# One hybrid decoder step: the last attention phase, and the start of the output phase woven into it

## Chip, cores and metric

One core of a Trainium2 chip. The metric is the device time of one execution in microseconds, as the median of several runs.

## What is computed

One layer of a decoder with two groups of heads beside each other, in fp32. All columns for queries, keys, values and gates come from one projection of the normalized input. The stick-breaking heads (`sb`) use a running sum of log probabilities from the right, the dilated heads (`dl`) a softmax with a distance penalty. Each group is normalized per head and gated, and both go through one output projection:

```python
h = rmsnorm(x, pre_w)
q_sb, k_sb, v_sb, g_sb, q_dl, k_dl, v_dl, g_dl = in_projection(h, w_in)
o_sb = stick_breaking(q_sb, k_sb, v_sb, sb_b)
o_dl = combine_by_denominator(dilated(q_dl, k_dl, v_dl, slopes))
y = concat([gated_branch(o_sb, g_sb, sb_w), gated_branch(o_dl, g_dl, dl_w)])
out = x + rmsnorm(y @ w_out, post_w)
```

This is done for a prompt of 1024 tokens and for 8 sequences of 8 new tokens (64 rows, "sample") with a cache of 256 positions in two pages of keys and values each. Width 1024, 8 heads of 64 in each group. The new keys and values and the shifted caches are outputs too.

## The kernel before

Heads go in pairs, four pairs for each group, one pair of a group per phase: eight phases. Matrix products are fp32 split into two parts (`_hi`, `_lo`) and made of three products: hi·hi, lo·hi, hi·lo. Each of the five engines runs its own list of instructions, written out by hand, and they meet at semaphores; no scheduler reorders anything.

**A phase** has 40 slots s (`NS`, two per step). In slot 2k PE transposes step k of the probabilities (T0 to T19, `turn_rows`, L808, 3 or 4 blocks of 128 columns) into one of two banks of `sc_bank`; ACT copies out the high part (`high_part`, L1111), DVE the rest (`low_part`, L1436, called low k here; the ACT copy is high k), and PE multiplies by the values one step later (`values`, L828, L829). T(k) needs the bank of the group before the last, so low(k-2). Beside that, slots hold the scores of the next rows (`score`, L793), their softening on ACT (`soften`, L1119) and rescaling on DVE (`running_sum`, L1486, L1488), and units of projection for the next phase (`project`, L711 to L713; a unit is three products over 384 or 256 + 64 tokens). Which unit goes to which slot is a table, `SHARE`.

**The last phase** (a `dl` pair, `"last"`) has only its own gate left to project: 24 units, two per slot in slots 0 to 11 (`last_units`). They go through DVE and ACT (`evacuate`, `follow`, `finish`). In slots 14, 16, ... 28 (`HIGH_AT`) ACT rounds the eight output-weight tiles (`output_weight`, L1188, `wo_raw` to `wo_hi`); POOL subtracts for `wo_lo` (L1762, two halves each), all eight one after the other, then squares half of the head outputs for the first mean (`square_chunk`, L1716). The loads of `wo_raw` overlap the projections' weights in memory and wait for the last unit. At slot 25 DVE prepares the first sample pair (`prepare`, L1569 to L1573, L1493, L1494): clears and fills `q_bd` and computes `s_bias`. At slots 29 and 32 PE turns cached keys (`turn_keys`, L835), at 34 it takes the first head mean ("M", L743).

**The output phase** has eight tiles of 128 tokens (`sample_tile`), each with 48 products of 512 columns (`output`, L933) and, between them, one sample pair: scores (L858), softening, transposes (L873), values (L890), transpose back (L897), and the turning of the next pair's keys. Tile 0 has the second head mean and waits for all eight output-weight splits and for its activations (`high` L1165, L1167 on ACT; `low` L1774, L1775 on POOL). A last tile holds the sample rows.

```python
HIGH_AT = {14 + 2 * e: e for e in range(8)}
...
    return UNITS_GATE[2 * s:2 * s + 2] + ([LAST_AT[s]] if s in LAST_AT else [])
...
            pe.wait_ge(wo_set, 8)
            for n in range(8):
                sample_tile(n)
```

## Time and profile before

| | before |
|---|---|
| runs, median (lowest to highest) | 880.16 us (879.92 to 882.42) |
| the profiled execution's time | 880.76 us |
| its span | 879.0 us |
| PE busy | 814.6 us (93%) |
| DVE busy | 568.7 us (65%) |
| ACT busy | 471.3 us (54%) |
| POOL busy | 307.6 us (35%) |
| mean granted TensorE clock | 0.978 |

A granted clock of 1 is TensorE at 2.4 GHz, 0.5 at 1.2 GHz. Busy times of engines overlap. Times in the rows below are microseconds from the start of the span. In a timeline a row is the start, the duration, the engine, the line, the operation, what it writes and reads, and the tile shape; in brackets the idle time of the engine before it and what ended that. An instruction's start is a firmer number than its end, since the engines are pipelined.

### The profile page before, as it was taken

What the parts mean: (1) busy time and instruction counts of PE and PEld (TensorE: products, weight loads), DVE (VectorE), ACT (ScalarE), POOL (GpSimd) and SP (SyncE); (2) the same over time, 40 slices, a digit from 0 to 9 for tenths busy, and PEclk for the clock granted to TensorE, in tenths of its full rate; (3) what the DMA queues carried; (4) which work ended last, traced back from release to release, by engine and by line L of the source; (5) the groups of instructions that cost most, each with busy time, mean ns of one, the idle gap of its engine ahead of it and who ended that gap; (6) DMA issues with size and microseconds to landing.
All of it is one profiled execution on the core that took longest, in us unless ns stands there. A gap on an engine that the chain in (4) does not pass through costs nothing.

```text
span 879.0 us, 16551 instructions
## 1 busy us (share of the span) xinstructions
PE 814.6 (93%) x5544; PEld 715.1 (81%) x5544; DVE 568.7 (65%) x1164; ACT 471.3 (54%) x918; POOL 307.6 (35%) x254
## 2 busy tenths in 40 slices
PE   3999999999989999996999999989979669999997
PEld 2888889999878998996889989878968556777775
DVE  5747787676678776766687776768676953323433
ACT  6516665543666655455566544566664843444432
POOL 2225554121445422315364221444600750232321
PEclk9999999999999999999999999999999779999999
DMA  8131222123311222221221212312114934767711
GB/s 284 43 104 50 43 60 78 41 50 93 102 34 46 78 66 44 81 89 58 44 81 47 76 45 79 107 40 48 51 54 118 307 118 131 215 201 230 228 72 50
DMA packets 140249, 83.15 MB, mean 95 GB/s; under 512 B 44418, under 2 KB 134274, under 8 KB 139906
## 3 DMA queue, kind: packets, MB, share of 16 engines
q1 hardware_dynamic: 138498, 69.46, 27.8%
q10 hardware_dynamic: 1664, 12.58, 4.1%
q8 instruction: 47, 0.77, 0.4%
q14 instruction: 40, 0.33, 0.1%
HBM read 64.98 MB, written 25.43 MB: 103 GB/s over the span
## 4 chain that ended last, share of the span: by engine, by line
PE 71%; issue 12%; DVE 7%; ACT 6%; POOL 3%; DMA 1%; SPq 0%; DVEq 0%; POOLq 0%; ACTq 0%
PE proj_bank L711 12%; PE proj_bank L713 11%; PE proj_bank L712 11%; PE sc_bank L933 10%; PE sc_bank L793 6%; PE sc_bank L808 5%; PE o_bank L828 3%; PE o_bank L829 3%; PE proj_bank L835 2%; PE sc_bank L743 2%; PE o_bank L890 2%; POOL w_hi L1695 1%; DVE split L1436 1%; PE sc_bank L982 1%; DVE work L1482 1%
## 5 line engine op out<-in xcount | busy, mean ns | idle before, releaser
L711 PE MATMUL proj_bank<-h_hi,w_hi 128*128 128x384 f32 (+1 forms) x768 | 279.1, 363 | 0.0
L713 PE MATMUL proj_bank<-h_hi,w_lo 128*128 128x384 f32 (+1 forms) x768 | 253.2, 330 | 0.0
L712 PE MATMUL proj_bank<-h_lo,w_hi 128*128 128x384 f32 (+1 forms) x768 | 252.6, 329 | 0.0
L1436 DVE TENSOR_TENSOR split<-sc_bank,split 128x512 fp32r<-128x512 f32 (+1 forms) x160 | 101.3, 633 | 114.9 <-ACT split L1111 111.4
L711 PEld LDWEIGHTS proj_bank<-h_hi,w_hi 128*128 128x128 f32 x768 | 146.3, 190 | 19.9 <-issue 15.9
L1721 POOL TENSOR_TENSOR work<-work 128x896 f32<-128x896 f32 (+7 forms) x64 | 94.8, 1486 | 182.1 <-DVE work L1482 182.1
L712 PEld LDWEIGHTS proj_bank<-h_lo,w_hi 128*128 128x128 f32 x768 | 146.7, 191 | 3.4 <-issue 3.4
L713 PEld LDWEIGHTS proj_bank<-h_hi,w_lo 128*128 128x128 f32 x768 | 145.7, 190 | 0.0
L1111 ACT ACTIVATE split<-sc_bank 128x512 fp32r<-128x512 f32 (+1 forms) x160 | 87.7, 549 | 100.7 <-PE sc_bank L808 100.0
L1695 POOL CAST w_hi<-w_raw 128x512 fp32r<-128x512 f32 x64 | 50.5, 788 | 162.7 <-PE proj_bank L713 133.4
L828 PE MATMUL o_bank<-split,v_st 128*128 128x256 f32 x320 | 86.3, 291 | 20.9 <-DVE split L1436 20.4
L808 PE MATMUL sc_bank<-consts,work 128*128 128x128 f32 x576 | 92.9, 280 | 12.1 <-ACT work L1132 5.9
L1482 DVE TENSOR_TENSOR_SCAN work<-work 128x896 f32<-128x896 f32 (+7 forms) x64 | 91.7, 1443 | 8.9 <-ACT work L1127 8.9
L808 PEld LDWEIGHTS sc_bank<-consts,work 128*128 128x128 f32 x576 | 72.7, 144 | 19.6 <-ACT work L1132 7.3
L1697 POOL TENSOR_TENSOR w_lo<-w_raw,w_hi 128x512 fp32r<-128x512 f32 x64 | 86.6, 1353 | 5.1
L828 PEld LDWEIGHTS o_bank<-split,v_st 128*128 128x128 f32 x320 | 61.7, 193 | 31.2 <-DVE split L1436 25.7
L829 PE MATMUL o_bank<-split,v_st 128*128 128x256 f32 x320 | 80.3, 284 | 0.0
L1125 ACT ACTIVATE work<-work 128x896 f32<-128x896 f32 (+7 forms) x64 | 43.7, 683 | 41.7 <-POOL work L1721 24.2
L829 PEld LDWEIGHTS o_bank<-split,v_st 128*128 128x128 f32 x320 | 62.0, 194 | 0.5 <-issue 0.5
L1119 ACT ACTIVATE work<-work,small 128x896 f32<-128x896 f32 (+7 forms) x64 | 49.4, 772 | 22.0 <-DVE small L1474 17.9
L933 PE MATMUL sc_bank<-wo_hi,y_lo 128*128 128x512 f32 x128 | 52.4, 410 | 0.0
L933 PE MATMUL sc_bank<-wo_hi,y_hi 128*128 128x512 f32 x128 | 52.4, 409 | 0.0
(151 smaller groups left out, 1329.7 us busy)
## 6 DMA issues: line engine op xcount, KB each, us to landing
w_raw<-in_w_in_dram SPq DMA_DIRECT2D x64, 256.0 KB, 2.9
work<-in_x_prompt_dram SPq DMA_DIRECT2D x8, 512.0 KB, 8.4
tables<-in_c_prompt_table_dram ACTq DMA_DIRECT2D x8, 512.0 KB, 3.7
out_dram<-in_cache_k_dil_dram ACTq DMA_DIRECT2D x8, 512.0 KB, 4.1
out_dram<-in_cache_v_dil_dram ACTq DMA_DIRECT2D x8, 512.0 KB, 4.0
kc<-in_cache_k_sb_dram SPq DMA_DIRECT2D x64, 64.0 KB, 1.9
vc<-in_cache_v_sb_dram SPq DMA_DIRECT2D x64, 64.0 KB
wo_raw<-in_w_out_dram SPq DMA_DIRECT2D x8, 512.0 KB, 9.9
```

Of the source, the lines that this page charges most:

```text
L711: mm(o, w_hi[s][:, k, :], h_hi[:, k, c0:c0 + n_all], start=(k == 0), stop=False)
L712: mm(o, w_hi[s][:, k, :], h_lo[:, k, c0:c0 + n_all], start=False, stop=False)
L713: last = mm(o, w_lo[s][:, k, :], h_hi[:, k, c0:c0 + n_all], start=False, stop=(k == NK - 1))
L808: last = mm(bank[:, P * x:P * x + P], work[:, ROW_OFF[h, n] + P * kb:ROW_OFF[h, n] + P * kb + P], ident, start=True, stop=True, is_transpo ...
L828: mm(o, st, a_hi[:, k % 2, at], start=(c == 0 and x == 0), stop=False, skip_group_check=True)
L829: last = mm(o, st, a_lo[:, k % 2, at], start=False, stop=(c == g and x == 1), skip_group_check=True)
L933: last = mm(sc_bank[:, 2 * b + half, :], y[:, b, e, :], w[:, e, 512 * half:512 * half + 512], start=(e == 0 and p == 0), stop=(e == 7 and ...
L1111: av(a_hi[:, k % 2, 0:n], turn_bank(name, ("T", k), odd)[:, 0:n], ACT.Copy).then_inc(high_set, 1)
L1436: ve.tensor_tensor(a_lo[:, k % 2, 0:n], turn_bank(name, ("T", k), odd)[:, 0:n], a_hi[:, k % 2, 0:n].bitcast(F32), ALU.subtract).then_inc(l ...
L1482: ve.tensor_tensor_scan(back, back, back, 0.0, ALU.add, ALU.max).then_inc(sb_sum, 1)
L1697: gp.tensor_tensor(w_lo[t % 2][:, ks, :], w_raw[:, h], w_hi[t % 2][:, ks, :].bitcast(F32), ALU.subtract)\
L1721: gp.tensor_tensor(row_tile(r), row_tile(r), sums[:, r % 2, 0:P * (ROWS[r][1] + 1)], ALU.subtract)\
```

## The change

1. The 24 gate units of the last phase are spread over slots 0 to 17, four in three slots, in place of 0 to 11.
2. The output weights are rounded on ACT in slots 20, 22, ... 34. POOL subtracts for six of them, DVE for the last two in slots 34 and 37 (`late_weight`).
3. The products of output tile 0 for the first four weight tiles, both halves, stand in slots 24, 26, ... 38 on PE (`first_output`). Their activations are loaded before the weights, rounded in slot 21, and POOL makes the remainder after its first weight tile. The rest of tile 0 is `first_tile`: four weight tiles with the sample pair's steps between.
4. Sample pair 0: preparation (`q_bd`, `s_bias`) at the start of the program, its three tensors in memory of their own, its mask loaded with the first constants; key turns in slots 28 and 30; scores in slot 33; softening, scan and shares in slots 35 to 38; the Exp after the last slot. The first head mean takes a bank of the rotation.
5. The last six rows' reciprocals go to `proj_bank` (PSUM), and the row is multiplied by that column with a TENSOR_TENSOR instead of TENSOR_SCALAR. The key turns wait for these rows.
6. SP: activations of tile 0 before the weights; the first new values and `post_row` wait for the last transposes, not the last values. POOL's second tile waits for the last gate product.

```diff
 def last_units(s):
 
-    return UNITS_GATE[2 * s:2 * s + 2] + ([LAST_AT[s]] if s in LAST_AT else [])
+    return UNITS_GATE[4 * s // 3:4 * (s + 1) // 3] + ([LAST_AT[s]] if s in LAST_AT else [])
...
-HIGH_AT = {14 + 2 * e: e for e in range(8)}
+HIGH_AT = {20 + 2 * e: e for e in range(8)}
+LAST_MEAN = 34
+FIRST_KEYS = {28: (0, 1), 30: (2, 3)}
+FIRST_OUT = {24 + 2 * x: (x // 2, x % 2) for x in range(8)}
...
+            sp.wait_ge(y_kept, 16 * 14)
+            load_y(0)
             sp.wait_ge(big_done, NBIG * 8)
             for e in range(8):
                 load_wo(e)
-            sp.wait_ge(y_kept, 16 * 14)
-            load_y(0)
             load_y(1)
...
+            def first_output(e, half):
+                if e == 0 and half == 0:
+                    pe.wait_ge(copied, NPIECES * 8)
+                    pe.wait_ge(first_lo, 1)
+                if half == 0 and e < 6:
+                    pe.wait_ge(wo_set, e + 1)
+                elif half == 0:
+                    pe.wait_ge(wo_late, e - 5)
+                if half == 0 and e == 7:
+                    pe.wait_ge(yl_set, 1)
+                for p, (y, w) in enumerate(((y_hi, wo_hi), (y_hi, wo_lo), (y_lo, wo_hi))):
+                    last = mm(sc_bank[:, half, :], y[:, 0, e, :], w[:, e, 512 * half:512 * half + 512],
+                              start=(e == 0 and p == 0), stop=(e == 7 and p == 2), skip_group_check=True)
+                if e == 7 and half == 1:
+                    last.then_inc(out_done, 1)
...
+            def first_tile():
+                def rest(e):
+                    for half in range(2):
+                        first_output(e, half)
+                rest(4)
+                sample_turn(0)
+                rest(5)
+                sample_values(0)
+                turn_keys(1, (0, 1))
+                rest(6)
+                sample_back(0)
+                small_group(2 * NPAIR + 1, "M", 1, None, None)
+                turn_keys(1, (2, 3))
+                rest(7)
+                pe.wait_ge(rooted, 4 * 8 + 3)
...
+                if isinstance(i, int) and i == NPAIR - 1 and r >= 10:
+                    share = proj_bank[:, 0, r:r + 1]
+                    ve.reciprocal(share, small[:, 8 + r % 4:9 + r % 4]).then_inc(dl_rec, 1)
+                    dve.wait_ge(dl_rec, NROWS * i + r + 1)
+                    ve.tensor_tensor(row, row, share.to_broadcast((P, P * (ROWS[r][1] + 1))), ALU.mult).then_inc(probable, 1)
+                    return
...
+            def late_weight(e):
+                dve.wait_ge(wo_hi_set, e + 1)
+                ve.tensor_tensor(wo_lo[:, e, :], wo_raw[:, e, :], wo_hi[:, e, :].bitcast(F32), ALU.subtract).then_inc(wo_late, 1)
...
-            for e in range(8):
+            for e in range(6):
                 pool.wait_ge(wo_hi_set, e + 1)
...
+                if e == 0:
+                    pool.wait_ge(first_hi, 1)
+                    gp.tensor_tensor(y_lo[:, 0, 0:7], y_in[:, 0], y_hi[:, 0, 0:7].bitcast(F32), ALU.subtract).then_inc(first_lo, 1)
             square_chunk(2 * NPAIR + 1, 0)
```

DVE around slot 24, before: rescalings (L1486, L1488), then the preparation of sample pair 0 (L1569 to L1494), then low13.

```order
L1486 RECIPROCAL small<-small 128x1 [waits dl_exp]
L1488 TENSOR_SCALAR work<-work,small 128x128 [waits dl_rec]
L1398 TENSOR_TENSOR head_t<-o_bank,head_t 64x512 [waits fold_hi]
L1569 MEMSET q_bd 128x256 [waits summed]
L1571 TENSOR_SCALAR s_bias<-bias_all,s_mask 128x4 [waits mask_in_s]
L1573 SCALAR_TENSOR_TENSOR s_bias<-bias_all,s_mask,s_bias 128x4 [waits consts_set]
L1493 COPY q_bd<-samp 64x8x8 [waits consts_set]
L1494 COPY q_bd<-samp 64x8x8
L1436 TENSOR_TENSOR split<-sc_bank,split 128x384 [waits high_set]
```

The same place now (L1552, L1554 are the rescalings, L1461 the fold, L1499 low13):

```order
L1552 RECIPROCAL proj_bank<-small 128x1 [waits dl_exp]
L1554 TENSOR_TENSOR work<-work,proj_bank 128x128 [waits dl_rec]
L1461 TENSOR_TENSOR head_t<-o_bank,head_t 64x512 [waits fold_hi]
L1499 TENSOR_TENSOR split<-sc_bank,split 128x384 [waits high_set]
L1552 RECIPROCAL proj_bank<-small 128x1 [waits dl_exp]
```

Five instructions between the fold and low13 are gone, and the rescaling has another form.

PE from the first head mean (L753 now, L743 before) on. Before:

```order
L743 MATMUL sc_bank<-mean_t,consts 128x512 [waits squared,copied]
L808 MATMUL sc_bank<-consts,work 128x128 [waits low_set,probable]
L808 MATMUL sc_bank<-consts,work 128x128 x2
L828 MATMUL o_bank<-split,v_st 128x256 [waits low_set]
L829 MATMUL o_bank<-split,v_st 128x256
```

Now (L818 are transposes, L838 and L839 values, L923 products of output tile 0):

```order
L753 MATMUL sc_bank<-mean_t,consts 128x512 [waits squared,low_set]
L923 MATMUL sc_bank<-wo_hi,y_hi 128x512
L923 MATMUL sc_bank<-wo_lo,y_hi 128x512
L923 MATMUL sc_bank<-wo_hi,y_lo 128x512
L818 MATMUL sc_bank<-consts,work 128x128 [waits low_set,probable]
L818 MATMUL sc_bank<-consts,work 128x128 x2
L838 MATMUL o_bank<-split,v_st 128x256 [waits low_set]
L839 MATMUL o_bank<-split,v_st 128x256
L838 MATMUL o_bank<-split,v_st 128x128
L839 MATMUL o_bank<-split,v_st 128x128
L923 MATMUL sc_bank<-wo_hi,y_hi 128x512 [waits wo_set]
```

Three products of the output tile stand behind the mean and after each step's values.

POOL after the last gate unit, now: the first weight tile's halves (L1841), the activations' remainder (L1845), ten more halves, and the square (L1795) that the mean waits for.

```order
L1841 TENSOR_TENSOR wo_lo<-wo_raw,wo_hi 128x512 [waits wo_hi_set,big_done]
L1841 TENSOR_TENSOR wo_lo<-wo_raw,wo_hi 128x512
L1845 TENSOR_TENSOR y_lo<-y_in,y_hi 128x896 [waits first_hi]
L1841 TENSOR_TENSOR wo_lo<-wo_raw,wo_hi 128x512 [waits wo_hi_set]
L1841 TENSOR_TENSOR wo_lo<-wo_raw,wo_hi 128x512
...
L1795 TENSOR_TENSOR mean_t<-head_t 128x512 [waits folded]
```

Before, sixteen halves stood there, then the square, and the activations' remainder (L1774) came after it.

## Rows read from the trace of the kernel before

**Rows 1.** Busy time by stretch: length, each engine's (count), granted clock, DMA share, GB/s.

```profile
657.49:680.85 23.36, 23.33 (x144) 20.56 (x145) 15.23 (x36) 11.33 (x21) 1.04 (x1) 0.95 0.40 114
680.85:708.10 27.25, 16.24 (x95) 12.79 (x93) 25.47 (x62) 20.06 (x41) 20.69 (x16) 0.74 0.84 284
680.85:744.61 63.76, 46.60 (x307) 36.12 (x304) 38.86 (x86) 36.05 (x69) 27.69 (x22) 0.81 0.58 186
```

The engines stand there in the order PE, PE weight load, DVE, ACT, POOL.

**Rows 2.** Timeline of PE: a projection unit, T6, waits, mean, tile 1.

```profile
680.41 0.31 PE L711 MATMUL proj_bank<-h_hi,w_hi 128*128 128x320 f32 x1
...
680.85 0.60 PE L808 MATMUL sc_bank<-consts,work 128*128 128x128 f32 x4
...
707.19 0.58 PE L828 MATMUL o_bank<-split,v_st 128*128 128x256 f32 x1 [5.10 <-DVE split L1436]
...
714.06 1.02 PE L743 MATMUL sc_bank<-mean_t,consts 128*128 128x512 f32 x2
...
719.34 0.39 PE L828 MATMUL o_bank<-split,v_st 128*128 128x256 f32 x1 [1.17 <-DVE split L1436]
...
744.61 0.64 PE L858 MATMUL proj_bank<-kct,q_bd 128*32 128x256 f32 x8
```

**Rows 3.** Timeline of DVE: low6, rescalings, low10, the preparation, low13.

```profile
683.66 0.69 DVE L1436 TENSOR_TENSOR split<-sc_bank,split 128x512 fp32r<-128x512 f32 x1 [1.11 <-ACT split L1111]
...
684.67 0.55 DVE L1488 TENSOR_SCALAR work<-work,small 128x640 f32<-128x640 f32 x1
...
687.35 1.30 DVE L1488 TENSOR_SCALAR work<-work,small 128x640 f32<-128x640 f32 x1
...
694.00 0.55 DVE L1436 TENSOR_TENSOR split<-sc_bank,split 128x384 fp32r<-128x384 f32 x1
...
702.27 0.27 DVE L1569 MEMSET q_bd<- 128x256 f32 x1
...
706.58 0.56 DVE L1436 TENSOR_TENSOR split<-sc_bank,split 128x384 fp32r<-128x384 f32 x1
```

**Rows 4.** Timeline of ACT: high10 and the softening of a row behind it.

```profile
692.14 0.47 ACT L1111 ACTIVATE split<-sc_bank 128x384 fp32r<-128x384 f32 x1
692.51 0.60 ACT L1119 ACTIVATE work<-work,small 128x384 f32<-128x384 f32 x1
```

**Rows 5.** The output weights' tile: duration ns min/median/max, starts; landing of its loads.

```profile
L1762 POOL TENSOR_TENSOR wo_lo<-wo_raw,wo_hi x16: 1252/1283/1520, 687.0 to 706.5; 128x512 fp32r<-128x512 f32 x16
...
L1188 ACT ACTIVATE wo_hi<-wo_raw x8: 1043/1048/1055, 685.8 to 702.6; 128x1024 fp32r<-128x1024 f32 x8
...
DMA to landing us min/median/max: 3.2/9.9/12.6
```

**Rows 6.** Timeline of POOL: the square and the activations' remainder.

```profile
712.60 1.04 POOL L1716 TENSOR_TENSOR mean_t<-head_t 128x512 f32<-128x512 f32 x1 [4.88 <-DVE head_t L1398]
719.24 2.09 POOL L1774 TENSOR_TENSOR y_lo<-y_in,y_hi 128x896 fp32r<-128x896 f32 x1 [5.60 <-ACT y_hi L1167]
```

**Rows 7.** Chain of waits through tile 0: start, duration, what.

```profile
723.95 3.71 PE sc_bank L933 x8
...
731.50 1.32 DVE es L1519 x2
...
733.58 0.65 ACT zs L1156
...
735.15 1.84 PE sc_bank L933 x8
737.00 1.85 PE o_bank L890 x48
...
739.87 1.40 PE sc_bank L933 x6
```

**Rows 8.** Timelines of DVE and POOL in an early phase: a multiply beside a square.

```profile
88.78 1.03 POOL L1716 TENSOR_TENSOR mean_t<-head_t 128x512 f32<-128x512 f32 x1
...
89.08 1.03 DVE L1382 TENSOR_TENSOR gated<-gated,turn 128x256 f32<-128x256 f32 x1
```

More of the change, by code:

```diff
@@ L206, in turn_order @@
         out += [u[0] for u in SHARE[name][s] if u and u[0][0] not in TILE]
+        if name == "last" and s == LAST_MEAN:
+            out.append(("M", 2))
     return out
@@ L377, in hymba_step @@
         wo_set = sem("wo_set")
+        wo_late = sem("wo_late")
+        first_hi = sem("first_hi")
+        first_lo = sem("first_lo")
         pages_in = sem("pages_in")
@@ L725, in bank_free @@
                     pe.wait_ge(low_set, NSTEPS * (ph - 1) + j + 1)
+                elif (what, j) == ("M", 2):
+                    pe.wait_ge(rooted, 4 * 8 + 1)
                 elif what == "TV":
@@ L732, in small_group @@
                 if name is None:
-                    if j == 0:
-                        pe.wait_ge(copied, NPIECES * 8)
-                    else:
-                        pe.wait_ge(low_set, NSTEPS * 8)
-                    out = sc_bank[:, 3 * j, :]
+                    pe.wait_ge(low_set, NSTEPS * 8)
+                    out = sc_bank[:, 3, :]
                 else:
@@ L740, in small_group @@
                     out = turn_bank(name, (kind, j), odd)
+                    if (kind, j) == ("M", 2):
+                        ph, j = 2 * NPAIR + 1, 0
                 if kind == "M":
@@ L911, in attention @@
                         values(ph, br, s // 2 - 1)
-                    if units == "last" and s in (29, 32):
-                        turn_keys(0, (0, 1) if s == 29 else (2, 3))
-                    if units == "last" and s == 34:
-                        small_group(2 * NPAIR + 1, "M", 0, None, None)
+                    if units == "last" and s in FIRST_KEYS:
+                        turn_keys(0, FIRST_KEYS[s])
+                    if units == "last" and s == 33:
+                        sample_scores(0)
+                    if units == "last" and s == LAST_MEAN:
+                        small_group(ph, "M", 2, units, units_before, 1 - br)
+                    if units == "last" and s in FIRST_OUT:
+                        first_output(*FIRST_OUT[s])
                 if first == 0:
@@ L948, in sample_tile @@
                 sample_scores(j)
-                output(b, 0, 8)
-                if n == 0:
-                    small_group(2 * NPAIR + 1, "M", 1, None, None)
-                output(b, 8, 24)
+                output(b, 0, 24)
                 if n == 7:
@@ L985, in last_output @@
                     last.then_inc(half_done, 1)
-            pe.wait_ge(wo_set, 8)
-            for n in range(8):
+            def first_tile():
[13 more added lines that the diff above has]
+                pe.wait_ge(rooted, 4 * 8 + 3)
+            first_tile()
+            for n in range(1, 8):
                 sample_tile(n)
@@ L1214, in attention @@
                         output_weight(HIGH_AT[s])
-                    if last and s in (29, 32):
-                        for g in (0, 1) if s == 29 else (2, 3):
+                    if last and s == 21:
+                        act.wait_ge(y_loaded[0], 16)
+                        av(y_hi[:, 0, 0:7], y_in[:, 0], ACT.Copy).then_inc(first_hi, 1)
+                    if last and s - 1 in FIRST_KEYS:
+                        for g in FIRST_KEYS[s - 1]:
                             copy_keys(g, proj_bank[:, g % 2, :])
-                    if last and s == 35:
-                        evacuate(2 * NPAIR + 1, 0, 0, (None, [("M", 0)]))
+                    if last and s == LAST_MEAN + 1:
+                        evacuate(2 * NPAIR + 1, 0, 0, ("last", [("M", 0)]))
+                    if last and s == 36:
+                        sample_soften(0)
                     if last and s == 38:
-                        high(0)
+                        act.wait_ge(gated_set, 17)
+                        av(y_hi[:, 0, 7], gated[:, 1, TOKENS[0] * P:TOKENS[0] * P + P], ACT.Copy).then_inc(yh_set, 1)
                     if first == 0 and s in (12, 32):
@@ L1262, in sample_tile @@
                 j = n
+                if n == 0:
+                    sample_weights(0)
+                    high(1)
+                    copy_keys(4, proj_bank[:, 0, :])
+                    copy_keys(5, proj_bank[:, 1, :])
+                    evacuate(2 * NPAIR + 1, 0, 0, (None, [("M", 1)]))
+                    copy_keys(6, proj_bank[:, 0, :])
+                    copy_keys(7, proj_bank[:, 1, :])
+                    return
                 if n < 7:
                     high(n + 1)
-                if n == 0:
-                    evacuate(2 * NPAIR + 1, 0, 0, (None, [("M", 1)]))
                 sample_soften(j)
-                if n >= 1:
-                    output_norm(n - 1)
+                output_norm(n - 1)
                 if j == 7:
```

61 lines of the change are left out of this document (35 added, 26 removed).

## Prediction

> **What bounds the kernel now.** I read the busy time by stretch first, then the timelines of TensorE (PE), VectorE (DVE), ScalarE (ACT) and GpSimd (POOL) over the last phase, then the chain of waits into the first output tile. T6 is the group of transposes at the start of slot 12 (slot s holds T(s/2)); low6 is the DVE subtraction that splits its result.
>
> In slots 0 to 11 PE is the bound: it is busy 23.33 of 23.36 us, DVE 15.23 [rows 1]. From T6 to the end of the old split work it is the other way round: DVE 25.47 of 27.25 us, PE 16.24, the granted clock 0.74 [rows 1]. One wait shows what DVE does to PE: 5.10 us before the product at 707.19 [rows 2]. Just ahead of it DVE spends 4.31 us (702.27 to 706.58) on preparing the first sample tile, with low13 queued behind [rows 3]; and its rescaling of rows is stretched: 640 columns take 0.55 us at 684.67 and 1.30 at 687.35, when POOL has begun its splits [rows 3]. After tile 0's start the chain runs through single steps: scan, Exp, transposes, products [rows 7]. The output tiles from 744.61 on [rows 2] keep order and counts, so what counts is when PE starts tile 1. I compute that time.
>
> **The change, part by part.** All legs are in the profiled execution's time, 880.76 us (0.6 above the median of 880.16).
>
> *Leg 1, T0 to T6.* Eight 256-token projection units leave slots 0 to 11. One takes 0.44 us (680.41 to T6 at 680.85 [rows 2]); PE is the bound there, so 8 x 0.44 = 3.5 us go. T0 starts the first stretch at 657.49, so T6 comes at 657.49 + 23.36 - 3.5 = 677.3. The units run again in slots 12 to 17, where PE waits 27.25 - 16.24 = 11.0 us now [rows 1]: that cover hides them, and would cost the 3.5 back if it were gone.
>
> *Leg 2, T6 to the end of the first output-weight copy (wo_hi), now in slot 20.* Low6 follows T6 by 2.8 us now (680.85 to 683.66); the gate columns ahead of it stay of that kind, I take 2.2. Low6 to low10 took 10.34 (683.66 to 694.00 [rows 3]). Out: the stretch of four rescalings, since POOL now starts after them; the widest lost 0.75 (1.30 - 0.55), I take 2.2 for the four. In: the last gate's evacuation and the second's product, four instructions of at most 0.5, less one moved out, 1.4; and a wait for ACT's Exp and Ln of that gate, nearest row 1.11 before low6 [rows 3], I take 1.3. That makes 10.9. ACT's high10 precedes low10 by 1.86 now (692.14 [rows 4], 694.00), I take 1.5; then high10 0.37, a softening 0.6 [rows 4] and the copy, 1.05 [rows 5]. The leg is 2.2 + 10.9 - 1.5 + 0.4 + 0.6 + 1.05 = 13.6; it ends at 690.9. The loads of these weights are issued at the end of slot 17, near 685 by this chain; the earliest lands in 3.2 us, the latest in 12.6 [rows 5]: 688 and, issued by 689, 702 at worst, ahead of their copies in slots 20 and 34.
>
> *Leg 3, POOL.* In its order now: six output-weight splits of two halves, 12 x 1.283 us [rows 5], the activations' remainder after the first, 2.09, then the square for the first head mean, 1.04 [rows 6]: 18.5 us, to 709.5. PE, in order, waits for this chain at slot 24 (the first output product needs the 2.09 piece, 695.6) and at slot 34 (the mean needs the square). Behind it queue T18, T19 and their values, and ACT and DVE wait for those. DVE is no longer late: low10 to low13 took 12.58 (694.00 to 706.58 [rows 3]), of which 4.31 move to the start of the program and some 3 of stretch go, because the new rescaling multiplies by a factor held in PSUM. ACT would be next, POOL last.
>
> *Leg 4, mean to tile 1.* From the mean (714.06) to the last values (719.34) it was 5.3 us [rows 2]; of the two new weight splits on DVE the first lies beside PE's wait for POOL, the second stands before low19: 1024 columns, twice low6's 0.69 [rows 3], 1.3. Then, all from [rows 7] unless said: scan and subtraction 2.1 (731.50 to 733.58), Exp and transposes 1.6 (to 735.15), six products 1.4 (739.87), values and key transposes 2.9 (737.00 to 739.87, the values 1.85 of it), six products 1.4, a short transpose back and the second mean 1.1 (the mean 1.02 [rows 2]), the other keys 1.0, six products 1.4: 12.9. With 5.3 and 1.3 the leg is 19.5; tile 1 starts at 729.0 instead of 744.61: **15.6 earlier**. The 24 products that slots 24 to 38 take up lie beside waits, so they cost nothing; without that cover, 24 x 0.23 = 5.6 (1.40 for six [rows 7]).
>
> *Small edits.* Preparing tile 0 moves to the start: nothing to 4.3 us (its price at 702.27 [rows 3]); phases like slots 0 to 11 leave DVE 8 us idle [rows 1], so I take 0.5. Loading the activations before the weights, and two loads released by the last transposes instead of the last values, are free: nobody waits for them in the rows. A granted clock at half level after the slot-34 wait: eight products took 3.71 after the wait before tile 0 (0.46 each, the 1.2 GHz level) against 0.23 at full [rows 7]. Some 4 us of PE work follow, of which 2 have slack: 0 to 4, I take 1.6.
>
> One row bears on DVE and POOL together: a two-input DVE multiply of 256 columns took 1.03 us at 89.08, beside a POOL instruction that began at 88.78, where low6 with twice the columns took 0.69 [rows 8, 3]; yet POOL's sixteen splits stayed at 1.252 to 1.520 [rows 5], so POOL itself was not held. The Trainium skill's page "SBUF — State Buffer", section "Who interferes with whom", says that a DVE instruction with two SBUF inputs contends with a POOL one that reads SBUF, and that whichever comes second is blocked until the first is done. The trace agrees for DVE's side and not, so far, for POOL's. By that rule the two late weight splits on DVE would hold POOL as well; the rule's sum would be 3.9 us later than mine.
>
> **Sum:** 880.76 - 15.6 + 0.5 + 1.6 = 867.3; less 0.6, a median of **867**.
>
> **Rivals.**
> - *Port contention on the long chain.* DVE's late splits hold POOL for 1.3 before slot 34 and are held twice themselves, 2 x 1.3: 3.9 later, **871**. For it: 1.03 at 89.08; against: POOL's steady splits. The Trainium skill's page "SBUF — State Buffer", cited above, speaks for this case.
> - *POOL starts earlier.* Leg 2 holds two values that I chose: the wait for the gate, 1.3, and DVE's backlog, which high10 need not sit out, 1.5 more. Without both POOL starts 2.8 earlier, PE idles less, and the half clock's 1.6 goes too: **862.5**. For it: ACT was busy only 20.06 of 27.25 us [rows 1]; against: the 1.11 of waiting at 683.66 [rows 3].
> - *The work moves, the end doesn't.* The program does what the diff says, but every product woven in pushes the chain on by its own wait, and tile 1 starts where it did: **880**. For it: PE's order is fixed, and three engines are near full between 680 and 709. Against: 4.3 us of DVE work leave outright.
> - *Slower: the half clock through the weave.* From T6 to 744.61 PE is busy 46.6 us at a clock of 0.81 [rows 1], 38 at full level, and 3.5 come from leg 1: 41.5. There are 744.6 - 677.3 = 67.3 us before it is late. If the waits at slots 24 and 34 drop PE to half level for a share f of that work, it takes 41.5 (1 + f): it decides at f = 0.62, and at three quarters costs 5.3, **886**. For it: 0.74 between 680 and 708; against: more work in each slot, not less.
>
> **How the numbers follow.** Chances: forecast 0.54, contention 0.18, POOL earlier 0.14, no gain 0.05, slower 0.09. A measurement tells about 0.3%, 2.6 us. Faster 0.54 + 0.18 + 0.14 = 0.86, same 0.05, slower 0.09. The low end is 858: the better case with the start (0.5) at nothing and a fifth of leg 4's 19.5 overlapped, 3.9 (its steps are taken one behind the other). The high end is 877: contention, 871, with the preparation at 4.3 instead of 0.5 and the half clock at its 4 instead of 1.6.
>
> **What would show it.** After: T6 20 us after T0; row rescalings under 0.6 us; no DVE block near slot 25; POOL's six splits continuous and the mean right behind; tile 1 about 16 us earlier; granted clock above 0.8 from T6 to tile 1 (0.81 before [rows 1]). I am wrong if the mean does not wait for POOL's square, if ACT stands before a weight copy for its load, or if tile 1's start moves by less than 8 us.

## The result, and the profile after

The changed kernel takes 869.48 us (median of 4 runs, 868.34 to 870.6), the kernel before 880.18 beside it: a ratio of 0.9873, 95% interval 0.9852 to 0.9894. The gain is small, 1.3%, but clear of the noise. The profiled execution has a span of 868.0 us (869.82 by its own time), against 879.0, so 11.0 us are to be found.

Busy time by stretch of the changed kernel answers to [rows 1], with the same columns; from T6 the stretches end at the mean (711.46) and at tile 1 (731.63), the fourth is the part of the weave that ran at half level:

```profile
658.89:679.27 20.38, 20.06 (x121) 16.95 (x121) 14.38 (x38) 9.75 (x18) 1.04 (x1) 0.94 0.46 130
679.27:711.46 32.19, 28.20 (x204) 23.83 (x202) 19.87 (x61) 25.57 (x53) 17.96 (x14) 0.84 0.74 258
679.27:731.63 52.36, 45.17 (x331) 35.94 (x330) 32.53 (x82) 36.84 (x72) 22.52 (x18) 0.90 0.63 210
692.13:702.37 10.24, 8.34 (x35) 6.85 (x33) 7.06 (x25) 8.78 (x19) 9.02 (x7) 0.50 1.05 388
```

T6 to tile 1 was 63.76 us with PE busy for 46.60 of it [rows 1]; it is 52.36 with 45.17. Of these 11.4 us, 10.0 are waiting that went (17.16 to 7.19). One stretch runs at half level, the 0.50 of the last row (1.2 GHz).

The timeline of PE answers to [rows 2] (start, duration, wait in brackets): T6, the two longest waits of the weave, the mean, the last values, tile 1, a new wait inside tile 1.

```profile
679.27 0.60 PE L818 MATMUL sc_bank<-consts,work 128*128 128x128 f32 x4
...
691.17 0.39 PE L838 MATMUL o_bank<-split,v_st 128*128 128x256 f32 x1 [1.82 <-DVE split L1499]
...
693.92 0.48 PE L803 MATMUL sc_bank<-k_hi,q_hi 64*128 64x128 f32 x2 [1.48 <-DVE small L1530]
...
711.46 1.10 PE L753 MATMUL sc_bank<-mean_t,consts 128*128 128x512 f32 x2 [0.21 <-POOL mean_t L1795]
...
717.96 0.39 PE L838 MATMUL o_bank<-split,v_st 128*128 128x256 f32 x1 [1.57 <-DVE split L1499]
...
731.63 0.64 PE L869 MATMUL proj_bank<-kct,q_bd 128*32 128x256 f32 x8 [0.35 <-ACT kct L1183]
...
740.19 0.65 PE L884 MATMUL proj_bank<-consts,zs 128*128 128x128 f32 x4 [1.71 <-DVE zs L1597]
```

The wait of 5.10 us at 707.19 [rows 2] is gone; the mean waits 0.21 for POOL. Tile 1 starts 12.98 us earlier (744.61 to 731.63). Then 1.95 of that is lost: tile 1 lasts 18.89 us (to 750.52), where it was 16.94. 12.98 - 1.95 is the 11.0 of the span.

DVE, for [rows 3]: low6, the same 640 columns rescaled, a rescaling by the PSUM factor beside POOL, low13, the second late weight split and the low part behind it.

```profile
681.81 0.69 DVE L1499 TENSOR_TENSOR split<-sc_bank,split 128x512 fp32r<-128x512 f32 x1 [1.32 <-ACT split L1156]
...
685.63 0.55 DVE L1558 TENSOR_SCALAR work<-work,small 128x640 f32<-128x640 f32 x1
...
693.98 0.55 DVE L1554 TENSOR_TENSOR work<-work,proj_bank 128x384 f32<-128x384 f32 x1
...
700.84 0.56 DVE L1499 TENSOR_TENSOR split<-sc_bank,split 128x384 fp32r<-128x384 f32 x1
...
716.22 1.22 DVE L1651 TENSOR_TENSOR wo_lo<-wo_raw,wo_hi 128x1024 fp32r<-128x1024 f32 x1
717.35 0.55 DVE L1499 TENSOR_TENSOR split<-sc_bank,split 128x384 fp32r<-128x384 f32 x1
```

POOL, for [rows 5, 6], one unbroken chain from its first split to the square (x counts the instructions that a row joins):

```profile
693.35 2.52 POOL L1841 TENSOR_TENSOR wo_lo<-wo_raw,wo_hi 128x512 fp32r<-128x512 f32 x2 [24.09 <-ACT wo_hi L1238]
695.82 2.10 POOL L1845 TENSOR_TENSOR y_lo<-y_in,y_hi 128x896 fp32r<-128x896 f32 x1
...
697.87 12.44 POOL L1841 TENSOR_TENSOR wo_lo<-wo_raw,wo_hi 128x512 fp32r<-128x512 f32 x10
710.25 1.06 POOL L1795 TENSOR_TENSOR mean_t<-head_t 128x512 f32<-128x512 f32 x1
```

**Tile 1's loss.** SyncE's issues (SPq) in the changed kernel:

```profile
719.38 4.02 SPq L597 DMA_DIRECT2D vc<-in_cache_v_dil_dram  x8
723.59 8.10 SPq L590 DMA_DIRECT2D kc<-in_cache_k_sb_dram  x16
731.79 0.39 SPq L647 DMA_DIRECT2D y_in<-out_dram  x1
```

and ACT's copy that needs this load, with the softening queued behind it:

```profile
736.20 0.95 ACT L1215 ACTIVATE y_hi<-y_in 128x896 fp32r<-128x896 f32 x1 [4.83 <-DMA y_in<-out_dram]
...
737.25 0.50 ACT L1194 ACTIVATE es<-zs,small 128x264 f32<-128x264 f32 x1
```

The same load in the kernel before, on SyncE:

```profile
734.95 0.39 SPq L638 DMA_DIRECT2D y_in<-out_dram  x1
```

That was 9.7 us ahead of tile 1; now it is issued as tile 1 starts. PE gained 13 us, SyncE's queue, which spends 8.1 us on issuing 16 key pages first, gained 3.2. It stands still until the last values are done, and these start at 717.96 instead of 719.34 [rows 2], only 1.4 earlier: the other 11.6 of PE's 13 us were gained behind them (last values to tile 1 took 25.27 and takes 13.67).

**T0's 1.40.** T0 stands at 658.89 instead of 657.49, and what moved it lies far ahead of the last phase, where both kernels have the same work. This window, 240 to 260 us, is of the kernel before:

```profile
240.00:260.00 20.00, 17.37 (x109) 15.07 (x109) 14.72 (x22) 13.84 (x22) 9.71 (x7) 1.00 0.10 28
```

and of the changed one:

```profile
240.00:260.00 20.00, 17.36 (x102) 15.29 (x101) 13.91 (x20) 13.29 (x21) 9.69 (x7) 0.91 0.09 27
```

The same busy time, but a granted clock of 0.91. A group of transposes starts at 248.53 before and at 247.95 after, 0.6 earlier; the next at 252.16 and 253.14, 1.0 later. So T0's place is partly chance, and below every kernel is measured from its own T0.

### The profile page after: what moved, and what is told of

The parts are those of the page before. It is cut to its first block, busy times and chain, and to the rows that moved or that the text cites. A ratio compares the mean times of both kernels' runs of the same rounds, so it can differ in the third digit from the quotient of the medians.

```text
span 868.0 us, 16550 instructions
## 1 busy us (share of the span) xinstructions
PE 812.2 (94%) x5544; PEld 713.4 (82%) x5544; DVE 565.9 (65%) x1166; ACT 470.4 (54%) x918; POOL 303.0 (35%) x250
## 4 chain that ended last, share of the span: by engine, by line
PE 66%; issue 12%; DVE 7%; ACT 6%; POOL 5%; SPq 2%; DMA 1%; DVEq 0%; POOLq 0%; ACTq 0%
PE proj_bank L720 12%; PE proj_bank L722 10%; PE proj_bank L721 10%; PE sc_bank L965 8%; PE sc_bank L803 6%; PE sc_bank L818 5%; PE o_bank L838 3%; PE o_bank L839 3%; POOL wo_lo L1841 2%; PE sc_bank L753 2%; PE o_bank L901 1%; POOL w_hi L1774 1%; PE proj_bank L845 1%; PE sc_bank L1009 1%; DVE work L1545 1%
## 5 line engine op out<-in xcount | busy, mean ns | idle before, releaser
L1499 DVE TENSOR_TENSOR split<-sc_bank,split 128x512 fp32r<-128x512 f32 (+1 forms) x160 | 101.3, 633 | 117.6 <-ACT split L1156 116.8
L1774 POOL CAST w_hi<-w_raw 128x512 fp32r<-128x512 f32 x64 | 50.9, 795 | 161.2 <-PE proj_bank L722 133.2
L818 PE MATMUL sc_bank<-consts,work 128*128 128x128 f32 x576 | 91.9, 278 | 12.1 <-ACT work L1177 5.9
L838 PE MATMUL o_bank<-split,v_st 128*128 128x256 f32 x320 | 85.6, 289 | 14.5 <-DVE split L1499 14.3
L818 PEld LDWEIGHTS sc_bank<-consts,work 128*128 128x128 f32 x576 | 72.4, 143 | 19.8 <-ACT work L1177 7.3
L838 PEld LDWEIGHTS o_bank<-split,v_st 128*128 128x128 f32 x320 | 61.5, 192 | 23.1 <-DVE split L1499 16.5
L839 PE MATMUL o_bank<-split,v_st 128*128 128x256 f32 x320 | 80.2, 284 | 0.0
L839 PEld LDWEIGHTS o_bank<-split,v_st 128*128 128x128 f32 x320 | 61.8, 193 | 0.5 <-issue 0.5
L1172 ACT ACTIVATE work<-work,one_c 128x896 f32<-128x896 f32 (+7 forms) x64 | 49.8, 778 | 2.1
L1530 DVE CUSTOM_DVE_ANT_0 work<-sc_bank,tables 128x512 f32<-128x512 f32 (+3 forms) x96 | 49.2, 549 | 1.4 <-PE sc_bank L803 1.3
```

Source lines behind the costliest of these rows:

```text
L818: last = mm(bank[:, P * x:P * x + P], work[:, ROW_OFF[h, n] + P * kb:ROW_OFF[h, n] + P * kb + P], ident, start=True, stop=True, is_transpo ...
L838: mm(o, st, a_hi[:, k % 2, at], start=(c == 0 and x == 0), stop=False, skip_group_check=True)
L839: last = mm(o, st, a_lo[:, k % 2, at], start=False, stop=(c == g and x == 1), skip_group_check=True)
L1499: ve.tensor_tensor(a_lo[:, k % 2, 0:n], turn_bank(name, ("T", k), odd)[:, 0:n], a_hi[:, k % 2, 0:n].bitcast(F32), ALU.subtract).then_inc(l ...
```

## The experiments

Each kernel is the changed one with the edit shown, except where another is named. The legs, in us, are differences between the starts of PE's rows T0, T6, mean, tile 1, tile 2 and the last product in each profiled execution. Ratios are to the kernel before, run beside each (881.6 us; 880.2 beside the changed kernel). Each profile is one execution; its time stands beside the median, and e3's, e9's and e11's are 2.4 to 3.8 us off theirs. Legs vary too: T0 to T6 holds the same instructions in the changed kernel, e1, e2, e5, e6, e7 and e9 and takes 20.20 to 21.56.

| kernel | T0 to T6 | T6 to mean | mean to tile 1 | tile 1 | T0 to last product | profiled | median | ratio, 95% |
|---|---|---|---|---|---|---|---|---|
| before | 23.36 | 33.21 | 30.55 | 16.94 | 215.60 | 880.76 | 880.2 | |
| changed | 20.38 | 32.19 | 20.17 | 18.89 | 203.20 | 869.82 | 869.5 | 0.9873 (0.9852 to 0.9894) |
| e1 | 20.37 | 32.23 | 20.16 | 16.95 | 202.50 | 869.25 | 868.9 | 0.9854 (0.9837 to 0.9871) |
| e2 | 20.20 | 31.72 | 20.12 | 19.14 | 202.76 | 868.60 | 868.3 | 0.9846 (0.9831 to 0.9861) |
| e3 | 23.30 | 30.34 | 20.17 | 18.62 | 203.98 | 866.88 | 870.6 | 0.9882 (0.9867 to 0.9897) |
| e4 | 23.45 | 30.37 | 20.17 | 19.14 | 204.63 | 871.66 | 872.2 | 0.9895 (0.9877 to 0.9912) |
| e5 | 21.56 | 32.53 | 20.16 | 18.67 | 204.85 | 869.72 | 869.4 | 0.985 (0.9829 to 0.987) |
| e6 | 20.22 | 37.11 | 20.39 | 18.80 | 208.23 | 873.83 | 874.3 | 0.9913 (0.9892 to 0.9933) |
| e7 | 20.23 | 31.70 | 19.60 | 16.95 | 200.00 | 865.46 | 865.5 | 0.9817 (0.9799 to 0.9834) |
| e8 | 20.98 | 29.53 | 19.88 | 16.96 | 198.89 | 864.05 | 865.0 | 0.9815 (0.9799 to 0.9831) |
| e9 | 20.22 | 36.26 | 20.14 | 18.70 | 207.13 | 871.17 | 873.6 | 0.9919 (0.9899 to 0.9939) |
| e10 | 21.02 | 29.22 | 20.43 | 16.97 | 199.15 | 864.22 | 865.6 | 0.9815 (0.9799 to 0.9832) |
| e11 | 24.63 | 36.85 | 20.09 | 18.63 | 211.75 | 878.64 | 876.0 | 0.9933 (0.9919 to 0.9946) |

**e1: the activations before the keys, for one tile**

```
-                    load_keys(n + 2)
-                    load_y(n + 2)
+                    if n == 0:
+                        load_y(2)
+                    load_keys(n + 2)
+                    if n > 0:
+                        load_y(n + 2)
```

> SyncE issues the load of the third output tile's activations before the 16 page loads of the third pair's keys, instead of behind them. Theory A (tile 1 lasts 18.89 us instead of 16.94 because this load left SyncE at 731.79 and ScalarE's copy at 736.20 waited 4.83 for it): the copy waits for no load, tile 1 is back to 16.9 to 17.1 us, the whole 1.8 to 2.0 us shorter than the changed kernel's 869.5, so about 867.6. Rival B (the pages come late in place of the activations, or the softening is late for another reason): tile 1 stays at 18.5 or more, or tile 2 takes the difference, total 869 to 870.

Tile 1 is back at 16.95 us, so the cause was this load. But tile 2 lasts 18.20 (748.77 to 766.97): ACT and PE of e1,

```profile
750.43 0.95 ACT L1218 ACTIVATE y_hi<-y_in 128x896 fp32r<-128x896 f32 x1 [3.20 <-DMA y_in<-out_dram]
```

```profile
756.63 0.66 PE L887 MATMUL proj_bank<-consts,zs 128*128 128x128 f32 x4 [1.02 <-ACT zs L1204]
```

The next tile's load stands in the same queue. 1.25 of the 1.95 come back there; from T0 to the last product 0.70 is left. A named the cause; the median, 868.9, lies between the two.

**e2: the square before the sixth split**

```
             for e in range(6):
+                if e == 5:
+                    square_chunk(2 * NPAIR + 1, 0)
                 pool.wait_ge(wo_hi_set, e + 1)
...
-            square_chunk(2 * NPAIR + 1, 0)
```

> On GpSimd the square for the mean comes before the sixth split of the output weights, not behind it; nothing else moves. Theory A (as predicted: GpSimd's chain of six splits, remainder and square sets when TensorE gets the mean): the square starts at about 707.9, the mean, and with it tile 1, come 2.3 us earlier, total about 867.2. Rival B (TensorE itself is not through slot 34 any earlier, since its last transpose of the slot starts at 710.23 with no wait from 702 on; the 0.21 us of waiting is all that GpSimd costs): the mean comes 0.2 us earlier and the total stays within 0.4 of the changed kernel's 869.5.

T0 to the mean falls by 0.65 (52.57 to 51.92), not 2.3, and the mean waits for nothing; PE's rows of e2:

```profile
709.20 0.55 PE L818 MATMUL sc_bank<-consts,work 128*128 128x128 f32 x3
...
710.06 1.02 PE L753 MATMUL sc_bank<-mean_t,consts 128*128 128x512 f32 x2
```

Rival B in substance: PE itself is hardly there earlier. Of the 0.65, 0.18 lies before T6, ahead of the edit; the median, 868.3, lies between the two theories' totals.

**e3, e4: the gates over 12 slots again, and in e4 the copies of the output weights from slot 14 as well**

```
-    return UNITS_GATE[4 * s // 3:4 * (s + 1) // 3] + ([LAST_AT[s]] if s in LAST_AT else [])
+    return UNITS_GATE[2 * s:2 * s + 2] + ([LAST_AT[s]] if s in LAST_AT else [])
...
-HIGH_AT = {20 + 2 * e: e for e in range(8)}
+HIGH_AT = {14 + 2 * e: e for e in range(8)}
```

> The gate projections are back in 12 slots of two units, all else as changed (output weights from slot 20). Theory A (as predicted, the sixth transpose is reached earlier because half a unit's steps per slot are gone, and everything up to tile 1 follows from there): T0 to T6 is back at 23 to 23.5 us, 3 us longer; tile 1 and the total come 2.5 to 3 us later, about 872.3. Rival B (TensorE has the same steps to do up to slot 20 either way, and catches up in slots 12 to 18): the first copy of the output weights comes at most 1 us later than 33.3 us behind T0, the total is 869 to 870.5. Rival C (TensorE runs out of work in slots 12 to 18 and its clock falls there): half level from about slot 12 on, total 873 or more.

T6 is 2.92 us later behind T0, as predicted, but the mean only 1.07 (53.64 against 52.57): T6 to the first copy of the weights shrinks from 12.89 to 11.02. Rival B, just outside its bounds (870.6 for at most 870.5). Something of C is there too: from T6 to the first copy the granted clock is 0.85, where it is 1.00 in the changed kernel, but far from C's price.

> Both numbers of the change undone, the joined end kept: gates in 12 slots of two units, output weights copied from slot 14 on. Theory A (the splits six slots later only follow from the gates, and GpSimd's chain starts six slots earlier here, so the mean waits for TensorE alone): T0 to T6 about 23.4 us, GpSimd done with its splits well before the mean, tile 1 0 to 3 us later than in the changed kernel, total 869.5 to 872.5. Rival B (ScalarE's copies and the weight loads in slots 14 to 20 delay the transposes' copies there, as in the kernel before, where T6 to the mean's end took 27.25 us at a granted clock of 0.74): T6 to the mean 3 us or more longer than the changed kernel's 32.2 us, total 874 to 878. What of the 10.7 us gain is left here is the worth of the joined end by itself.

T0 to tile 1 is 73.99, 1.25 more than the changed kernel's 72.74 and 13.1 less than the 87.12 before. Theory A. By these legs the spread and the later copies together are worth 1.25 us, everything else in the change 13.1; by the ratios they are worth 1.9 (0.9895 against 0.9873), and the intervals overlap.

**e5: the last rescalings from SBUF**

```
-                if isinstance(i, int) and i == NPAIR - 1 and r >= 10:
+                if False:
```

> The last six rescalings of probability rows take their factor from SBUF in a TENSOR_SCALAR again, not from a PSUM bank in a TENSOR_TENSOR. Five of the six run beside GpSimd's splits. Theory A (as predicted from the row of 1.30 beside the row of 0.55: that form is stretched to twice its time or more while GpSimd splits): rows of 128 to 384 columns take 0.6 to 1.3 us instead of 0.29 to 0.55, VectorE's low parts come 0.5 to 1.5 us later, and T0 to the mean grows from 52.6 to 53.5 or more, total 870.5 to 872. Rival B (the form is not what stretched it): 0.2 to 0.55 us each, T0 to the mean 52.6, total 869 to 870.

DVE's rows of e5, the third to the last of the six:

```profile
696.06 1.60 DVE L1558 TENSOR_SCALAR work<-work,small 128x256 f32<-128x256 f32 x1
...
698.71 0.35 DVE L1558 TENSOR_SCALAR work<-work,small 128x256 f32<-128x256 f32 x1
...
699.17 1.11 DVE L1558 TENSOR_SCALAR work<-work,small 128x128 f32<-128x128 f32 x1
...
701.44 1.30 DVE L1558 TENSOR_SCALAR work<-work,small 128x128 f32<-128x128 f32 x1
```

In the changed kernel the same four took 0.42, 0.42, 0.29, 0.29. So the stretch is shown, as A said, but not its price: it costs T6 to the mean 0.34 us, and the total is B's. T0 to the mean did grow to 54.09, but 1.18 of that lies before T6, ahead of the edit, where the granted clock was 0.88 instead of 0.94.

**e6: all eight splits on POOL**

```
-            for e in range(6):
+            for e in range(8):
                 pool.wait_ge(wo_hi_set, e + 1)
...
-                    if last and s in (34, 37):
-                        late_weight(6 if s == 34 else 7)
```

(and the first output's wait takes the eight splits from POOL's semaphore)

> All eight splits of the output weights on GpSimd, none on VectorE. GpSimd's chain is two splits, 5.1 us, longer, and the mean waits for it in every theory: about 5.1 us. Theory A (as predicted for a wait of that length: TensorE falls to half level behind it, at 1.6 us): T0 to the mean 57.5, mean to tile 1 20 to 21.5 us at a granted clock below 0.95, total 874 to 876. Rival B (the clock stays, and VectorE without its second late split gives the 1.57 us of waiting at 717.96 back): mean to tile 1 18.5 to 19.2 us, total 872.5 to 873.8.

PE at the mean, and the stretch from there to tile 1, of e6:

```profile
715.24 2.04 PE L753 MATMUL sc_bank<-mean_t,consts 128*128 128x512 f32 x2 [5.23 <-POOL mean_t L1793]
```

```profile
715.24:735.63 20.39, 18.18 (x127) 12.77 (x128) 9.37 (x17) 10.60 (x19) 4.46 (x4) 0.93 0.44 133
```

The wait is 5.23, the two products behind it take 2.04 instead of 1.10: the half level that I had predicted behind such a wait (0.93 over the leg, 1.00 in the changed kernel). The wait at the last values, 1.57 in the changed kernel, is 0.38, and still the leg is 0.2 longer. Theory A.

**e7: three moves together**

```
-                    load_keys(n + 2)
                     load_y(n + 2)
+                    load_keys(n + 2)
...
-                    if last and s in (34, 37):
-                        late_weight(6 if s == 34 else 7)
+                    if last and s == 34:
+                        late_weight(6)
...
                 if last:
+                    late_weight(7)
                     fold(ph, 3)
```

(and the square before the sixth split, as in e2)

> Three moves together, each with a stretch of its own: SyncE issues every tile's activations before the keys of the same step; GpSimd squares before its sixth split; VectorE's second late split goes behind the last step of the weave. Theory A (each removes the wait that stands there): T0 to the mean 51.9 (as with the square alone), mean to tile 1 18.7 to 19.2 instead of 20.17 because the wait of 1.57 us at the last values shrinks to 0.5 or less, tile 1 and tile 2 16.95 us each; from T0 to the last matmul 199.8 to 200.8 instead of 203.2, total 866 to 867.5. Rival B (what is taken away comes back in the next tile, as 1.25 us did behind the activations loaded earlier for tile 1 alone): tile 1 or tile 2 above 17.5, from T0 to the last matmul 201.8 or more, total 868 or more.

Tile 1 and tile 2 take 16.95 each (729.31, 746.26, 763.20): the loads are repaired for good. The wait at the last values is 0.43, but mean to tile 1 falls by 0.57 only, since two short waits behind it grew (at the transposes from 0.54 to 0.74, at the values from 0.73 to 1.18). Theory A but for that leg; the median, 865.5, is half a us below its range.

**e8, e10: the three moves, the gates over 15 slots, the copies from slot 18 or 20** (to e7)

```
-    return UNITS_GATE[4 * s // 3:4 * (s + 1) // 3] + ([LAST_AT[s]] if s in LAST_AT else [])
+    return UNITS_GATE[8 * s // 5:8 * (s + 1) // 5] + ([LAST_AT[s]] if s in LAST_AT else [])
...
-HIGH_AT = {20 + 2 * e: e for e in range(8)}
+HIGH_AT = {18 + 2 * e: e for e in range(8)}
```

> The three moves, and the gate projections over 15 slots with the copies of the output weights from slot 18. Theory A (the spread trades half a unit's steps per slot early against waits on the last gate unit's results near slot 18, so 15 slots stand between 12, where T0 to tile 1 took 73.8 us, and 18, where it took 72.7): T0 to the mean 52 to 52.8, total 866 to 868, not better than with 18. Rival B (the waits of 1.82 and 1.48 us at slots 18 to 20 come from the last gate units meeting the first copies; with the gates gone by slot 15 they shrink, and the stretch at half level behind them, 8.1 us long, goes or shrinks): T0 to the mean 49 to 51.3, total 863.5 to 865.5.

> As the run with the three moves and gates over 15 slots, but the output weights copied from slot 20 again, not 18: it tells the spread from the start of the copies. Theory A (what took the half level away was that gates and copies no longer meet near slot 18): T0 to the mean 50 to 51, granted clock from the first copy to the mean above 0.95, total 864.5 to 866. Rival B (the earlier start of ScalarE's copies and GpSimd's splits did it): T0 to the mean 51.5 to 52.5 with a stretch at half level again, total 865.5 to 867.

T0 to the mean in e7, with T6 to the mean under it:

```profile
657.78:709.71 51.93, 48.05 (x322) 40.71 (x323) 34.15 (x95) 34.95 (x70) 18.66 (x15) 0.88 0.63 211
678.01:709.71 31.70, 28.15 (x203) 23.93 (x202) 19.75 (x60) 25.19 (x52) 17.61 (x14) 0.84 0.76 267
```

and in e10:

```profile
657.38:707.62 50.24, 44.89 (x322) 37.90 (x323) 33.83 (x95) 35.28 (x70) 17.31 (x14) 0.98 0.67 218
678.40:707.62 29.22, 23.87 (x195) 19.64 (x193) 19.47 (x61) 24.01 (x50) 16.27 (x13) 1.00 0.82 284
```

From T6 on the granted clock is 1.00 in e10, and in e8 too: B for the first, A for the second. From T0 to the mean, with the same 322 matmul rows, PE's busy time falls by 3.2 us, and waits take 1.5 back (50.24 - 44.89 = 5.35 against 3.88): 1.7 us are left. For the granted clock the spread matters, not the start of the copies: all seven profiled executions with the gates over 18 slots (changed, e1, e2, e5, e6, e7, e9) have 10.2 us at 0.50 between T6 and the mean, the two over 15 slots none. That this holds in every execution is not shown: over the whole span e8 was granted 0.991 in two of its five, the profiled one among them, and 0.980 to 0.983 in three. In time e7, e8 and e10 cannot be told apart (865.0 to 865.6); all three are faster than both kernels (their intervals end at 0.9834 or below, the changed kernel's begins at 0.9852).

**e9: the first sample tile prepared in slot 25 again**

```
+                    if last and s == 25:
+                        ve.memset(q_bd[:], 0.0)
...
+                        prepare(0)
...
-            ve.memset(q_bd[:], 0.0)
...
-            prepare(0)
```

> The preparation of the first sample tile (two memset and bias instructions and a reduction to one column, then two copies of the queries) goes back to slot 25 on VectorE, all else as changed. Theory A (as predicted, these 4.31 us stood in front of low13 and TensorE waited for it): they take 3 to 4.3 us again beside GpSimd's splits, TensorE waits 2 us or more before the values of slot 26 or 28, T0 to the mean grows from 52.6 to 54.5 to 56.5, total 871 to 873. Rival B (the products of the woven end and GpSimd's chain cover it now: TensorE has work queued and VectorE was idle between its low parts): T0 to the mean 52.6 to 53.2, total 869 to 870. In either, T0 itself stays at 657.2 to 658.2 where the granted clock shows no dip at 240 to 260 us, and at 658.7 to 659.2 where it does, since the start is not what moved it.

DVE's block, the copies beside POOL's splits, and PE's wait behind it, of e9:

```profile
698.08 0.27 DVE L1638 MEMSET q_bd<- 128x256 f32 x1
...
700.20 1.22 DVE L1563 COPY q_bd<-samp 64x64 f32<-64x64 f32 x1
701.43 1.21 DVE L1564 COPY q_bd<-samp 64x64 f32<-64x64 f32 x1
702.68 0.56 DVE L1499 TENSOR_TENSOR split<-sc_bank,split 128x384 fp32r<-128x384 f32 x1
```

```profile
703.29 0.58 PE L838 MATMUL o_bank<-split,v_st 128*128 128x256 f32 x1 [3.21 <-DVE split L1499]
```

T0 to the mean 56.48, 3.91 more; theory A, with a median 0.6 above its range. The 3.91 are 85% of the block's 4.60 us; 2.7 of them are waiting, 1.2 more busy time at a lower granted clock (0.81 from T6 to the mean, 0.84 in the changed kernel). T0 itself came at 656.34, outside what I had given for a window without a dip. Its lead over e10 (657.38) is there at PE's first head mean already, 90.34 against 91.40; the cause is open.

**e11: the joined end alone** (e9's, e4's and e5's edits together)

> The joined end alone: gates in 12 slots, output weights from slot 14, the last rescalings from SBUF, the first sample tile prepared in slot 25; what is left of the change is the weaving of the first tile's scores and products into slots 24 to 38 and the two splits of the output weights on VectorE. Theory A (as predicted: VectorE is the bound from T6 to the mean in the kernel before, and without these helps it is so again): T6 to the mean 33 us or more as before (33.2), T0 to tile 1 76.8 to 79, total 873 to 876. Rival B (the gain is the joined end's, and the helps matter for 2 us at most because TensorE's woven products stand where it waited): T0 to tile 1 74 to 75.5, total 870.5 to 873.

T0 to tile 1 is 81.57, beyond A's 79; 1.2 of it lies before T6, and this execution, 878.64, is the slowest of the six (the others 874.89 to 876.50). T6 to the mean is 36.85, 3.6 more than before the change, with the old wait back, on PE:

```profile
710.01 0.58 PE L838 MATMUL o_bank<-split,v_st 128*128 128x256 f32 x1 [5.39 <-DVE split L1499]
```

B is out by the median too (876.0 for at most 873): without the helps on DVE the joined end keeps 5.9 us of the whole change's 11.2 by the ratios (0.9933 and 0.9873); in this execution it is 5.6 of 14.4 (87.12 to 81.57; to 72.74 with all).

## Why the prediction was right, and where it was not

The sum was 867 for 869.5, tile 1 729.0 for 731.63. Term by term:

- **Start, 0.5.** T0 came 1.40 later, but chiefly by the granted clock at 248 to 252 us, not by the preparation: in the five runs whose clock went as before in every window read (1.00 at 240 to 260, 0.85 or 0.86 at 400 to 420, and so on: e2, e6, e7, e8, e10), T0 stands at 657.38 to 658.14, against 657.49. The preparation (56 to 88 us) costs nothing that can be told at the start: PE's first head mean comes at 90.62 to 91.88 in the ten kernels that have it there, at 91.26 (before), 90.34 (e9) and 91.79 (e11) in those that don't. Whether the 0.5 was right is not shown. It takes 3.9 us off the end (e9).
- **Leg 1, 19.9: 20.38.** The size was right (e3: 2.92 us come back), its cover was not. "The units run again in slots 12 to 17, where PE waits 11.0 us now: that cover hides them" failed as a step. The 11.0 are PE's waiting from T6 to 708.10, slots 12 to 28, and 5.10 of them stand in front of 707.19. In slots 12 to 17, up to T9, PE waits 2.07 us, before the change (first row) and in e3 (second) alike:

```profile
680.85:688.56 7.71, 5.64 (x38) 3.98 (x35) 6.42 (x21) 6.34 (x14) 1.53 (x2) 0.90 0.86 303
```

```profile
678.51:686.21 7.70, 5.63 (x38) 3.97 (x35) 6.32 (x22) 5.61 (x14) 0.00 (x0) 0.90 0.94 335
```

So 1.9 of the 2.9 are paid back in slots 12 to 20 (T6 to the first copy is 12.89 in the changed kernel with PE busy for 11.06, in e3 11.02 with 8.95). The spread and the later copies together are worth 1.25 (e4).
- **Leg 2, 13.6: 13.93** (679.27 to 693.20), with low6 to low10 10.82 for 10.9 and high10 1.44 ahead of low10 for 1.5, so both chosen terms are near; no wait by ACT for a weight load.
- **Leg 3, 18.5: 18.26**, POOL unbroken and the square right behind, as said. Yet that the mean waits for this chain is half the truth: making it 5.1 longer costs 5.0 to tile 1 (e6, 77.72 against 72.74), making it a split shorter gives 0.65 (e2). PE and POOL arrive within 0.2 us of each other. PE's own lateness is partly the half level at 692.13 to 702.37. And from T6 to the mean PE is busy for 28.20 of 32.19, so that the woven products "cost nothing" beside waits is not shown: no run takes them out alone.
- **Leg 4, 19.5: 20.17.** Where the joined end pays: 30.55 before. The second late split did delay the last values (717.35 behind 716.22, PE waits 1.57); taking it away gave back a third of that (e7).
- **The half clock, 1.6.** It did not come where I put it, since the wait there was 0.21 and the granted clock from the mean to tile 1 was 1.00. e6 shows that it would have come behind a wait of 5. It came in the weave instead: the granted clock fell at 692.13, behind the wait of 1.82 and ahead of the one of 1.48. T0 to the mean is 1.7 us shorter where the half level is gone (51.93 in e7, 50.24 in e10), but e10's gates are spread otherwise too; the price of the half level alone was not measured.
- **"The output tiles ... keep order and counts, so what counts is when PE starts tile 1."** This step failed: 1.95 us in tile 1. The late load is none of those that were moved and called free; it is the third tile's, whose place in SyncE's queue the change left alone. I looked for who waits for those loads in the old rows, where SyncE was 9.7 us ahead; I did not move PE's 15.6 us past SyncE's queue, which stands behind the last values and whose issuing of 8.1 us stays.

That the sum came within 2.5 us (869.82 for 867.3 in the profiled execution) is partly luck. Tile 1 came 2.6 late and lost 1.95 more to a load that I had put at nothing; set against these 4.6 were 0.5 and 1.6, added for the start and the half clock, neither of which came as I had put it.

The rivals: *contention* did not come true, because the late splits fell behind POOL's last one (711.81, when POOL's splits had ended and its square had begun at 710.25). *POOL starts earlier* did not either: it started at 693.35, not 690.9 - 2.8. *No gain* and *slower* are out; 8.34 us of PE's work ran at half level, which would be 4.2 at full: a share of 0.10 of the 41.0 (45.17 - 4.17) that PE's work from T6 to tile 1 then comes to, far from 0.62.

Shown apart, by T0 to tile 1 of the profiled executions: 87.12 before; 81.57 with the joined end alone; 73.99 with preparation and rescaling moved too; 72.74 with the spread and the later copies. The middle step, 7.6, is not to be trusted: e11's profiled execution was 2.6 us above its median. By the ratios (1, 0.9933, 0.9895, 0.9873) the steps are some 5.9, 3.3 and 1.9 us, the last two known to about 2 us each. The middle one is then no more than its parts measured singly on the changed kernel: 4.1 for the preparation (e9, 0.9919) and nothing that can be told for the rescaling (e5, 0.985).

## What to carry to other kernels

When a chain is shortened by several us, pass the new times through every queue that feeds what comes behind it, the issuing engine's first: a load that was 10 us early is late once its consumer moves by 13 and its queue by 3. A wait in the old profile is cover for moved work only if it stands in the slots that the work moves to: 11.0 us of waiting in a stretch were 2.07 in the slots that counted. Where two engines arrive together, one sided tests mislead: lengthen and shorten the suspect, since the one costs in full (5.0) and the other gives little (0.65). And put a profiled execution's time beside the median before its legs are subtracted.

## What the runs showed of the hardware that was not expected

**DVE was held by POOL for up to 1.2 us, a split on POOL by DVE for 0.25.** In e10 the first late split came while POOL was in its last one; DVE and POOL:

```profile
708.34 2.08 DVE L1652 TENSOR_TENSOR wo_lo<-wo_raw,wo_hi 128x1024 fp32r<-128x1024 f32 x1
```

```profile
706.81 2.53 POOL L1844 TENSOR_TENSOR wo_lo<-wo_raw,wo_hi 128x512 fp32r<-128x512 f32 x2
```

2.08 instead of 1.21, as if it began at POOL's end (709.34 + 1.21 = 710.55; it ended at 710.42), while POOL's twelve splits stayed at 1.276 to 1.309. The Trainium skill's page "SBUF — State Buffer", section "Who interferes with whom", says that of two such instructions the second to come is blocked for the whole of the first; these rows agree. POOL is held too, though less. Before the change its second split began while the rescaling of [rows 3] at 687.35 was still to finish, and took 1.52 instead of 1.28:

```profile
688.27 1.52 POOL L1762 TENSOR_TENSOR wo_lo<-wo_raw,wo_hi 128x512 fp32r<-128x512 f32 x1
```

The longest splits of e4, e5 and e11 (1.53, 1.42, 1.53) also began beside a rescaling from SBUF. So the prediction's "POOL itself was not held" passed over the 1.520 of [rows 5]. That POOL is held for 1.3, as its rule sum had it, no run shows.

**More waiting, higher clock.** From T0 to the mean e10 idles more than e7 (5.35 us against 3.88) and is granted more, 0.98 against 0.88; e8 is like e10. The waits in the weave of e8 were 1.42, 0.81, 1.24, 1.02, 0.28 and 0.79 us, those of e7 1.82, 1.25 and 0.43; in e7 the granted clock fell at 690.62, between the first two. What decides was not tried.

**The clock falls at 248 us in some executions and not in others**, behind a wait of 2.4 us that both kernels have (2.39 and 2.38): the granted clock of 240 to 260 us is 0.91 or 0.83 in the changed kernel, e1, e4, e5 and e11 and 1.00 in the other eight. It moves T0 by more than most terms of this sum.
